# Four 32-column products side by side for the first norm's scale, and three early projection chunks instead of two

### What is the reference?

```python
cond = jax.nn.silu(c)
mod = cond @ w_ada[l] + b_ada[l]          # 2048 x 12288 weights for one row
sh1, sc1, gt1, sh2, sc2, gt2 = [m[:, None, :] for m in jnp.split(mod, N_MOD, axis=-1)]
h = rms_norm(x, g_pre_mix[l]) * (1.0 + sc1) + sh1
y = token_mixing(h, ...)                  # begins with p = h @ w_in + b_in
...
x = x + gt1 * rms_norm(y, g_post_mix[l])
```

### Which lines change?

The scale's products of one load now go to four strips of 32 output partitions, one for each 128 rows, so the four strips hold partial sums; a column with ones at partitions 0, 32, 64 and 96 adds them up and turns the row into columns in one product, in place of the transposes. Three chunks, not two, are begun early (twelve early groups, the third in the two transpose banks), with all scale products of quarter c + 1 between the three groups of quarter c. On VectorE a quarter's scale no longer follows two shift units of the next. Loads, splits, side work of the remaining 60 groups and the rounds of the transpose banks are put in a matching order.

```diff
-N_EARLY = 8
-SIDE = [N_EARLY + round(i * 62 / 35) for i in range(36)]
+X_EARLY = 3
+N_EARLY = 4 * X_EARLY
+SIDE = [N_EARLY + round(i * 58 / 35) for i in range(36)]
...
+        sel = u("quarter_ones", [P, 1], 120.96875)
...
-                load(s % 4, a["w_stream"][s % 2 * 4 + s // 2])
-
-            for p in range(N_FRONT):
-                first(p)
-                if p >= 7 and p % 4 == 3:
-                    early(p // 4 - 1)
-            early(N_EARLY - 1)
+                load(s % 4, a["w_stream"][s % X_EARLY * 4 + s // X_EARLY])
+
+            for c in range(4):
+                for p in range(8):
+                    first(8 * c + p)
+                    if p == 5:
+                        early(X_EARLY * c)
+                early(X_EARLY * c + 1)
+                early(X_EARLY * c + 2)
...
+            chain(g.memset(sel[:], 0.0))
+            for q in range(4):
+                chain(g.memset(sel[32 * q:32 * q + 1], 1.0))
...
+            pool.wait_ge(ada_used, 2 * GK)
             bias_row(0)
...
             for c in range(4):
-                if c == 3:
-                    split()
-                    split()
+                split()
                 if c > 0:
                     act.wait_ge(ada_used, GK * (c + 1))
                     sc.activation(rowc[:], ms[c % 2][:], ACT.Copy).then_inc(sem("row_copied"), 1)
...
-                if c < 3:
-                    split()
-                    split()
+                split()
+                split()
...
+            split()
             for c in range(4):
+                first_rows(c)
+                split()
                 if c < 3:
-                    first_shifts(GK * (c + 1), GK * (c + 1) + 2)
-                    first_rows(c)
+                    first_shifts(GK * (c + 1), GK * (c + 1) + 1)
+                split()
+                if c < 3:
+                    first_shifts(GK * (c + 1) + 1, GK * (c + 1) + 3)
                     split()
-                    first_shifts(GK * (c + 1) + 2, GK * (c + 2))
-                    split()
-                else:
-                    split()
-                    split()
-                    first_rows(c)
+                    first_shifts(GK * (c + 1) + 3, GK * (c + 2))
...
-                        ins = mm(ms[c % 2][:], cond[:, k:k + 1].to_broadcast([P, P]), adaf[n % 4][:, q], start=k == 0, stop=k == KD - 1)
+                        ins = mm(ms[c % 2][32 * q:32 * q + 32], cond[:, k:k + 1].to_broadcast([P, 32]), adaf[n % 4][:, q],
+                                 start=g == 0, stop=g == GK - 1)
...
-                    tr(ms[c % 2][:, f * P:(f + 1) * P], rowc[:, f * P:(f + 1) * P], ident[:])
+                    mm(ms[c % 2][:, f * P:f * P + 1], rowc[:, f * P:(f + 1) * P], sel[:], start=True, stop=True)
...
             first_product(0)
-            first_mods(1, 0, 2)
-            chunks.add(2)
+            chunks.add(X_EARLY)
+            early_out = [bank(0), bank(1), [tp[0][:], tp[1][:]]]
...
-            for c in range(2):
-                early(2 * c)
-                first_mods(c + 1, 2, GK)
-                first_mods(c + 2, 0, 1)
-                first_product(c + 1)
-                early(2 * c + 1)
-                first_mods(c + 2, 1, 2)
-            early(4)
-            first_mods(3, 2, GK)
-            first_product(3)
-            early(5)
-            early(6)
-            early(7)
+            for c in range(4):
+                early(X_EARLY * c)
+                if c < 3:
+                    first_mods(c + 1, 0, 2)
+                early(X_EARLY * c + 1)
+                if c < 3:
+                    first_mods(c + 1, 2, 3)
+                early(X_EARLY * c + 2)
+                if c < 3:
+                    first_mods(c + 1, 3, GK)
+                    first_product(c + 1)
```

More of the change, by code:

```diff
@@ L61 @@
 V_, U_, Z_, Q_, K_, VA_ = range(BRANCH)
-ROUNDS1 = ["ws0", "ws1", "mod0", "sgu0", "sgu1", "mod1", "qk0", "mod2", "p0", "p1", "p2", "p3", "qk1", "mod3",
-           "p4", "p5", "mod4", "p6", "p7", "qk2", "mod_rows1", "mod5", "p8", "p9", "p10", "p11", "qk3", "mod6",
-           "p12", "p13", "mod7", "p14", "p15", "mod8"]
-N_EARLY = 8
-SIDE = [N_EARLY + round(i * 62 / 35) for i in range(36)]
+ROUNDS1 = ["ws0", "ws1", "mod0", "sgu0", "sgu1", "qk0", "mod1", "p0", "p1", "p2", "mod2", "p3", "qk1", "p4", "mod3",
+           "p5", "p6", "p7", "qk2", "mod4", "mod_rows1", "p8", "p9", "mod5", "p10", "p11", "qk3", "p12", "mod6",
+           "p13", "p14", "p15", "mod7", "mod8"]
+X_EARLY = 3
+N_EARLY = 4 * X_EARLY
+SIDE = [N_EARLY + round(i * 58 / 35) for i in range(36)]
 R1 = {n: 8 + i for i, n in enumerate(ROUNDS1)}
@@ L363, in _ @@
                 load_ada(ada1, j, a["ada_stream"][N_FRONT + j])
-            for s in range(4, G_IN1):
+            for s in range(N_EARLY - 4, G_IN1):
                 sp.wait_ge(pe_used, s + 1)
@@ L368, in _ @@
                 for r in range(A_IN - 2):
-                    if max(SIDE[r] - 2, 4) == s:
+                    if max(SIDE[r] - 2, N_EARLY - 4) == s:
                         sp.wait_ge(mod_used, A_FIRST + r + 1)
@@ L881, in pool_out @@
                 sc.activation(y3T[0][:, 2, 2 * r:2 * r + 2], yp[:, 2 * r:2 * r + 2], ACT.Copy).then_inc(sem("yp_hi"), 1)
-            to(9)
+            to(12)
             gelu(V_)
-            to(10)
+            to(13)
             gelu(U_)
-            to(12)
+            to(15)
             act.wait_ge(sem("v_cent"), 1)
             squares(lambda k: pg[:, V_, k], lambda k: sc1[:].rearrange("p a b -> p (a b)"), P, (0, 1)).then_inc(sem("ssq"), 1)
-            to(13)
+            to(16)
             for r in range(2):
                 copy_round(R1[f"ws{r}"], wsT[:, 4 * r:4 * r + 4].rearrange("p a b -> p (a b)"), C)
-            to(20)
+            to(23)
             for r in range(2):
@@ L896, in _ @@
             act.wait_ge(sem("ld_small"), 48)
-            to(23)
+            to(24)
             pool_out(0)
-            to(26)
-            pool_out(1)
             units = Tally()
@@ L921, in _ @@
                 qk_copy(hp)
+                if hp == 0:
+                    pool_out(1)
                 for n in range(4):
@@ L1403, in evac @@
                 n = c - BRANCH
-                dve.wait_ge(pe_used, 4 * c + 4 if c else N_EARLY - 1)
+                dve.wait_ge(pe_used, 4 * c + 4 if c >= X_EARLY else N_EARLY - X_EARLY + c + 1)
                 dve.wait_ge(sem(f"ld_brow{c % 2}"), (c // 2 + 1) * 16)
@@ L1408, in evac @@
                 o = pg[:, c] if n < 0 else gs1[n % 2][:]
+                if c == 2:
+                    v.tensor_tensor(o[:, 0], tp[0][:], brow[:, 0], ALU.add)
+                    v.tensor_tensor(o[:, 1], tp[1][:], brow[:, 0], ALU.add).then_inc(acc_free, 1)
+                    return
                 v.tensor_tensor(o, bank(c)[:], brow[:, c % 2:c % 2 + 1, :].to_broadcast([P, TT, C]), ALU.add).then_inc(acc_free, 1)
@@ L1417, in to @@
                     split()
-                    if m.n == N_EARLY + 1:
-                        evac(0)
-                    elif m.n % 4 == 2 and m.n < 4 * (BRANCH + 12) + 6:
+                    if N_EARLY < m.n <= N_EARLY + X_EARLY:
+                        evac(m.n - N_EARLY - 1)
+                    elif m.n % 4 == 2 and N_EARLY + 6 <= m.n < 4 * (BRANCH + 12) + 6:
                         evac((m.n - 6) // 4)
@@ L1446, in pool_lo @@
                 v.tensor_tensor(y3T[1][:, 2, k], yp[:, k], y3T[0][:, 2, k].bitcast(F32), ALU.subtract).then_inc(sem("yp_lo"), 1)
-            to(10)
+            to(14)
             dve.wait_ge(sem("ld_mcol"), 16)
@@ L1457, in _ @@
             dve.sem_inc(sem("v_cent"), 1)
-            to(14)
+            to(17)
             rstd_wait()
@@ L1462, in _ @@
             dve.sem_inc(sem("v_norm"), 1)
-            to(16)
+            to(19)
             dve.wait_ge(sem("p_act"), 2)
@@ L1472, in _ @@
             mod_cols(0)
-            to(20)
+            to(23)
+            pooled(0)
             for r in range(2):
                 lo_round(R1[f"sgu{r}"], *(d[:, 0, 2 * r:2 * r + 2].rearrange("p a b -> p (a b)") for d in (y3T[1], y3T[0])))
-            to(21)
-            pooled(0)
-            to(24)
+            to(25)
+            pooled(1)
+            to(26)
+            pool_lo(0)
+            to(27)
             mod_cols(1)
-            pool_lo(0)
-            pooled(1)
-            to(27)
+            to(28)
             pool_lo(1)
@@ L1506, in _ @@
                     to(b + 4 + 2 * n)
-                    j = {(0, 1): 2, (1, 0): 3, (1, 3): 4, (2, 1): 5, (3, 0): 6, (3, 3): 7}.get((hp, n))
+                    j = {(0, 3): 2, (1, 1): 3, (2, 0): 4, (2, 2): 5, (3, 1): 6}.get((hp, n))
                     if j:
@@ L1520, in _ @@
                     v.tensor_scalar(sc1[:, u_ % 2, 0:w], sc1[:, u_ % 2, 0:w], rinv[:, f:f + 1], None, ALU.mult).then_inc(sem("p_scaled"), 1)
+            to(67)
+            mod_cols(7)
             to(68)
@@ L2156, in rows_group @@
                 for t in range(TT):
```

(63 more changed lines are left out.)

### Where does the old version spend its time?

The page is one execution under the profiler, slowest core; times in us unless marked ns, Lnnn a source line. Parts: engine busy times, 40 slices in busy tenths (PEclk is TensorE's granted clock), DMA queues, the critical chain, the costliest instruction groups (busy, mean ns, idle before and its releaser), DMA issues.

```text
span 3052.7 us, 43018 instructions
## 1 busy us (share of the span) xinstructions
PE 2943.0 (96%) x17992; PEld 2574.1 (84%) x17992; DVE 1849.5 (61%) x1839; ACT 1273.0 (42%) x1228; POOL 328.0 (11%) x465
## 2 busy tenths in 40 slices
PE   7999999997999999999899999989999999999998
PEld 3687777877999999788687888867889999999886
DVE  5777777796777775444546455655555555555444
ACT  2334544335444454343534433443444434343333
POOL 1000000000000000000104946620000000000000
PEclk9999999998999999999899998999999999999999
DMA  9977878894666655655546642226655555555564
GB/s 409 348 278 273 298 267 296 283 371 147 242 236 226 228 202 184 222 195 205 195 149 226 221 162 78 90 78 218 235 190 181 193 192 192 192 192 206 207 218 167
DMA packets 109632, 663.41 MB, mean 217 GB/s; under 512 B 23472, under 2 KB 25712, under 8 KB 33328
## 3 DMA queue, kind: packets, MB, share of 16 engines
q1 hardware_dynamic: 101584, 626.96, 56.7%
q0 software_dynamic: 7920, 34.61, 3.2%
HBM read 644.14 MB, written 17.38 MB: 217 GB/s over the span
## 4 chain that ended last, share of the span: by engine, by line
PE 89%; DVE 3%; DMA 3%; ACT 2%; SPq 1%; issue 1%; POOL 0%; DVEq 0%; ACTq 0%; POOLq 0%
PE acc L2067 27%; PE acc L2068 27%; PE acc L2069 27%; DMA ada<-ada_stream 1%; PE tp L2116 1%; DMA w_raw<-w_stream 1%; PE ms L2140 1%; DVE w_lo L1298 1%; DVE mod_sum L1353 1%; ACT w_hi L805 1%; PE ms L2572 1%; PE acc L2601 0%; PE acc L2611 0%; SPq L431 0%; PE ms L2571 0%
## 5 line engine op out<-in xcount | busy, mean ns | idle before, releaser
L1298 DVE TENSOR_TENSOR w_lo<-w_raw,w_hi 128x2048 fp32r<-128x2048 f32 x484 | 1106.7, 2296 | 734.0 <-ACT w_hi L805 715.0
L805 ACT ACTIVATE w_hi<-w_raw 128x2048 fp32r<-128x2048 f32 x484 | 922.6, 1915 | 898.0 <-DMA w_raw<-w_stream 895.7
L2067 PE MATMUL acc<-h2T_hi,w_lo 128*128 128x256 f32 x2816 | 783.5, 278 | 0.0
L2068 PE MATMUL acc<-h2T_lo,w_hi 128*128 128x256 f32 x2816 | 782.5, 278 | 0.0
L2069 PE MATMUL acc<-h2T_hi,w_hi 128*128 128x256 f32 x2816 | 782.5, 278 | 0.0
L2068 PEld LDWEIGHTS acc<-h2T_lo,w_hi 128*128 128x128 f32 x2816 | 531.4, 189 | 0.0
L2069 PEld LDWEIGHTS acc<-h2T_hi,w_hi 128*128 128x128 f32 x2816 | 531.0, 189 | 0.0
L2067 PEld LDWEIGHTS acc<-h2T_hi,w_lo 128*128 128x128 f32 x2816 | 530.4, 188 | 0.0
L2067 PE MATMUL acc<-w_hi,hid_lo 128*128 128x512 f32 x704 | 275.4, 391 | 6.4 <-DVE w_lo L1298 6.4
L2068 PE MATMUL acc<-w_lo,hid_hi 128*128 128x512 f32 x704 | 274.8, 390 | 0.0
L2069 PE MATMUL acc<-w_hi,hid_hi 128*128 128x512 f32 x704 | 274.6, 390 | 0.0
(11 more groups left out here) (523 smaller groups left out, 3907.3 us busy)
## 6 DMA issues: line engine op xcount, KB each, us to landing
w_raw<-w_stream SPq DMA_DIRECT2D x484, 1024.0 KB, 4.8
ada<-ada_stream SPq DMA_DIRECT2D x80, 1024.0 KB, 7.4
ada_first<-ada_stream SPq DMA_DIRECT2D x16, 1024.0 KB, 12.0
g_dram<-gates_out SPq DMA_DIRECT2D x12, 512.0 KB, 9.0
gates_in<-g_dram POOLq DMA_DIRECT2D x12, 512.0 KB, 6.3
bias_rows<-b_in POOLq DMA_DIRECT2D x18, 256.0 KB, 6.7
x_res<-x POOLq DMA_DIRECT2D x2, 2048.0 KB, 13.9
g_dram<-gate_stage SPq DMA_DIRECT2D x8, 512.0 KB, 6.0
```

The source lines that it names most:

```text
L805: sc.activation(whi[:, s % 4], raw[:, s % 4], ACT.Copy).then_inc(hi_made, 1)
L1298: v.tensor_tensor(wlo[:, s % 4], raw[:, s % 4], whi[:, s % 4].bitcast(F32), ALU.subtract).then_inc(lo_made, 1)
L2067: mm(o, sl, mh, start=start, stop=False, skip_group_check=share)
L2068: mm(o, sh, ml, start=False, stop=False, skip_group_check=share)
```

### How long did it take before?

| what | value |
|---|---|
| measured, median of three runs | 3051.2 us |
| span of the profiled execution | 3052.7 us |
| TensorE busy | 2943.0 us, 96% |
| VectorE busy | 1849.5 us, 61% |
| ScalarE busy | 1273.0 us, 42% |
| TensorE's share of the chain that ended last | 89% |
| DMA moved | 663.41 MB, mean 217 GB/s |

### What did the forecast say?

TensorE was taken as the bound: input near 44 us, then 66.6, 3.6, 20, 15 and some 3 us end twelve groups at 152 us, not 160.8, a gain of 8. Forecast 3043 us, 3029 to 3060 in 8 cases of 10.

### What happened to the run time?

The kernel now needs 0.59% more time.

The changed kernel takes 3071.4 us (median of six runs, 3063.2 to 3080.5), the kernel before 3055.4 us on the same chip (median of six, 3046.9 to 3058.5). The ratio is 1.0059 with a 95% interval of 1.004 to 1.0078: slower by some 18 us (16 by the medians), where a gain of 8 was forecast. The profiled execution of the changed kernel took 3080.5 us (span 3078.7), the longest of its six.

A forecast was written before the change was run, and what follows sets the result against it.

The forecast's parts named there:

- The step that failed: After twelve early groups: TensorE is the limit in both kernels, so the end of those groups is what counts.
- The front: Stretch of the early groups: twelve groups end at 152 us, against 160.8 us in the old kernel, a gain of 8.
- Twelve early groups: Early groups on TensorE: 66.6 us of work for the twelve, which with the other terms end at 152 us.
- The first quarter: Start of the front: two shift units of about 3.1 us dropped ahead of it, so its input is ready near 44 us.
- A unit of scale products: Front, new kernel: if only neighbours overlap, a unit costs some 1.7 us rather than 0.9; twelve units 20 us.
- The old unit of 3.43 us: Front, old kernel: six units of scale products take 10.3 us at x24 records, hence 3.43 us per four products.
- the clock: Front: gaps before new quarters lower TensorE's clock, costing some 3 us.
- The gaps themselves: Front: each new quarter waits for its scale, the ScalarE part and the low part, about 5 us three times, 15 us.
- The strongest way to slower: Front: strips run one after another, twelve units take 41 us, the front ends 12 us later, near 3064 us.
- the prediction's bound of loads: Front: eleven loads of 1.05 MB a quarter at 426 GB/s take 27 us and forbid much more gain.

### Why was the prediction wrong?

**The main cause.** The changed kernel also shifted the side work of the first attention (sums, products and columns of the other modulation rows, done between the weight groups). There VectorE now adds the columns of four side products one group behind the product on TensorE, where they stood three groups behind it before. VectorE has its splits done ahead of TensorE, so it reaches the addition early and stands: four waits of 4.0 to 8.3 us, 25.0 us in all. Behind it in the queue stand the softmax and the emptying of gate chunks; TensorE then waited at four score transposes 1.8, 2.9, 5.6 and 2.8 us, 13 us, and the three longer ones are followed by products of 0.63 us and not 0.39 (the granted clock is 0.50 from 439.5 to 442 us, the lower of its two levels, 1.2 GHz). The four steps make 21 us in the ends of groups. With nothing changed but these additions put behind the softmax scaling, the kernel took 3054.2 us, a ratio of 1.0006 (0.9986 to 1.0025) to the kernel before; with nothing but the short distance put into the kernel before, it took 3071.0 us, 1.0063 (1.0039 to 1.0086), as the change itself did (1.0059). Undone and done alone, it accounts for the loss; of the 21 us, the split between waits and low clock is read from the trace and was not tested.

**The step that failed** is the sentence that TensorE is the limit in both kernels behind the front, so that the front's end is what counts. It held for the kernel before (TensorE had one wait of 3.0 us from 235 to 500 us). In the changed kernel it waited six times there, 18.8 us in all, for scores that VectorE had not scaled yet, and the front's lead of 7.5 us at the end of twelve groups became a lag of 19.4 us at group 84. That it would hold after was assumed: the change moves products, columns and sums of 60 groups, and the new places were not counted against each other. These lines, which the diff shown ahead leaves out, have it: VectorE's places for the columns (head pair, unit), and below them TensorE's new places for four of the products.

```diff
-                    j = {(0, 1): 2, (1, 0): 3, (1, 3): 4, (2, 1): 5, (3, 0): 6, (3, 3): 7}.get((hp, n))
+                    j = {(0, 3): 2, (1, 1): 3, (2, 0): 4, (2, 2): 5, (3, 1): 6}.get((hp, n))
...
+                    j = {(0, 2): 2, (1, 0): 3, (2, 1): 5, (3, 0): 6}.get((hp, n))
```

Product 3, say, now comes behind the first softmax unit of head pair 1, and its columns at the start of the second. The step would have given too much even without this: with the additions put back, the lead of 7.4 us was 2.9 at group 84, and the time was not clearly different from the kernel before.

**The front** came out right, by luck: two errors cancel. Twelve early groups were to end at 152 us and ended at 153.9. The first quarter was ready at 45.1 us (44 forecast). A unit of scale products, the four of one load, was put at 1.7 us, on the thought that the two passes of one product (its two records in the trace) follow each other and only neighbours overlap. From the second quarter on a unit took 0.96 to 1.07 us: the four first records start within 0.02 us of each other and the four second ones 0.43 us or a little more behind them, so all four strips run together, 12 us for twelve units and not 20. The old unit of 3.43 us was read rightly, though the text divided 10.3 us by six units, and the row's 24 records are three. The Trainium skill, TensorE: Matmul & The Clock Gate, Part 3: Packing small matmuls, says that matmuls whose outputs lie in different 32-partition strips run concurrently, and gives 2.38 times for three; the trace agrees, with 3.43 us against 1.07 or less for four. That saving went to the clock: at the start of the four quarters 11, 12, 13 and 6 products of the first group run at 0.43 us and not 0.23 (granted clock 0.50 from 75.5 to 80 us), some 10 us in all where 3 were put. The gaps themselves took about 7 us from the last scale unit to the new quarter, 21 us for three, where 18.6 were put. The lead of 7.5 us then shrank to 3.6 with the next group, which waits 2.0 us and starts with slow products again, and to 2.6 by group 27.

**The strongest way to slower** that was named, strips that run one after another, did not happen (1.07 us a unit and not 3.43); the real one stood outside the front. Slower by over 0.5% had been given a chance of 0.12.

**The strips alone**, put into the kernel before with its two early chunks and its order, brought 3047.5 us, a ratio of 0.9985 (0.9968 to 1.0003): no difference that is clear, though TensorE's scale work in the front fell from 60 to 20 us. Once the products are short, the loads pace the quarters there, 24.5 us each where ten loads need 24.7, as the prediction's bound of loads had it. In the changed kernel they do not: its quarters follow at 30.2 us, and eleven loads need 27.

### What carries over to other kernels?

When a change renumbers side work, count for each pair of producer and consumer on different engines how many groups the one stands behind the other, before and after: here VectorE ran ahead of TensorE, and at a distance of one group in place of three it stood for 4.0 to 8.3 us. Put a consumer that nobody waits for behind the operations that somebody does wait for. And where loads or another engine pace a stretch, a saving in TensorE turns into gaps, which cost twice here, once as time and, behind most of them, once as low clock.

### What did the runs show of the hardware?

Four float products of 512 columns into four 32-partition strips ran together: eight records in 1.07 us, sixteen in 1.92, against 3.60 us for eight with 128 columns. In the first quarter, each behind a wait of 4.3 us or more, a unit took 1.93 us.

After an idle time of 4.02 us, three times, TensorE's products ran at 0.63 us for 12, 13 and 6 products (granted clock 0.74 to 0.76 in the windows of 20 us with the first two, 0.50 in a stretch inside). The length of the wait alone did not decide: 2.00 us at 155.87 was followed by a first product of 0.77 us and others of 0.63, while in the kernel with the late additions a wait of 1.12 us was followed by 0.47 us, and one of 3.25 us, at 642.92, by 0.50 us and then 0.39 to 0.40 (granted clock 1.00 from 643 to 648 us).
